# The end of each branch of a three-layer transformer kernel, run token tile by token tile

## The edit

A branch's last four weight blocks (`LEAD = 4`) go through token tile 0, then through token tile 1, in all six branches; in the MLPs the last up blocks are moved ahead of the last four down blocks, and the weight stream is stored in that order. The gated residual, the squares for the root of y and of x, and the final store run tile by tile, in halves of 512 columns. For the norm between layers 1 and 2, `norm_final` is multiplied in first (`ZN`) and the roots of both norms come from sums of squares of X and ZN. Some of the modulation vectors are summed as rows (`ada_rows`, up to four vectors into rows of two banks), copied by ScalarE, and turned by transposes; the others stay columns, and are placed between the transposes of tile 0 and tile 1. VectorE makes the low parts of the first two blocks of the next product, and GpSimd waits for the split of h before it goes on.

```diff
+LEAD = 4
-BY_DVE = [FIRST_CHUNK[name] + i for name, first, n in [("v", HIGHS, NKEYS + 2), ("mlp2", HIGHS, 64), ("mlp3", HIGHS, 64)]
-          for i in range(first, n)]
+BY_DVE = [FIRST_CHUNK[name] + i for name, first, n in [("wq", 0, 2), ("v", HIGHS, NKEYS + 2), ("mlp2", 0, 2), ("mlp2", HIGHS, 64 + 2),
+                                                    ("mlp3", 0, 2), ("mlp3", HIGHS, 64)] for i in range(first, n)]
...
             for t in range(TT):
-                sp.wait_ge(S["x_ready"], 7 * TT + t + 1 - TT)
-                sp.dma_start(a["out"][0, t * P:(t + 1) * P, :], X[:, t, :]).then_inc(S["stored"], 16)
+                for hf in range(2):
+                    sp.wait_ge(S["x_ready"], x_group(6, t, hf))
+                    sp.dma_start(a["out"][0, t * P:(t + 1) * P, cols[hf]], X[:, t, cols[hf]]).then_inc(S["stored"], 16)
...
+            def split_done(n):
+                pool.wait_ge(S["ht_by_dve"], 12 * (n + 1))
...
+            def ada_row_half(accs, bank, hf):
+                n = len(accs)
+                for v, acc in enumerate(accs):
+                    m = pe.matmul(banks[0:n, bank + hf, :], one_of[:, 5 - v:5 - v + n], acc[:, hf * 512:(hf + 1) * 512],
+                                  start=v == 0, stop=v == n - 1)
...
+            def ada_turned(n, call):
+
+                pe.wait_ge(S["ada_rows_taken"], ROW_CALLS.index(call) + 1)
+                for b in range(DB):
+                    m = pe.transpose(banks[:, SUM_BANK[call], b * n:(b + 1) * n], A(ADA_ROWS[call], D)[0:n, b * P:(b + 1) * P], ident[0:n, 0:n])
+                m.then_inc(S["ada_summed"], 1)
...
             def deep(name, chunks, cols, per=1, ready=None, y=None, rows_after=()):
 
-                for c in range(chunks):
+                lead = LEAD if y is not None else 0
+                for c in range(chunks - lead):
...
+                for t in range(TT if lead else 0):
+                    for k in range(chunks - lead, chunks):
+                        w = arrived_split(chunk[name] + k)
+                        if not t:
+                            ready(k)
+                        for hf in range(2):
+                            m = passes(y_part(t, hf), h_tile(k, t), columns_of(w, hf * 512, 512), False, k == DB - 1)
+                            if k == DB - 1 and not (t and hf):
+                                m.then_inc(S["y_part"], 1)
+                        if t:
+                            m.then_inc(S["chunk_used"], 1)
...
-            pe.wait_ge(S["ada_used"], ADA_BEFORE["layer2"] + 6 * DB)
-            ada_columns([A(first, D) for first in A_ACC2], 4)
...
-                for j in range(28, 31):
-                    up(c0 + 1 + 2 * j, o0 + 1 + j)
-                    down(c0 + 2 + 2 * j, j)
-                down(c0 + 63, 31, last=True)
-
-            norm_transpose(2)
+                for j in range(29, 32):
+                    up(c0 + 28 + j, o0 + j)
+                for t in range(TT):
+                    for j in range(32 - LEAD, 32):
+                        w = arrived_split(c0 + 32 + j)
+                        pe.wait_ge(S["hidden_ready"], h0 + j + 1)
+                        m = down_tile(w, j, t, False, j == 31)
+                        if t:
+                            m.then_inc(S["chunk_used"], 1)
+
+            layer2_rows = [A(first, D) for first in A_ACC2[2:]]
+
+            def summed_2():
+                ada_columns([A(first, D) for first in A_ACC2[:2]], 4)
+                pe.wait_ge(S["x_ready"], x_group(1, 1, 1))
+                ada_row_half(layer2_rows, 2, 0)
+            pe.wait_ge(S["gate_rows_taken"], 2)
+            norm_transpose(2, summed_2)
+            ada_row_half(layer2_rows, 2, 1)
...
-            pe.wait_ge(S["ada_used"], ADA_BEFORE["mlp2"] + 4 * DB)
-            ada_columns([A(first, D) for first in A_ACC3[2:]], 6)
-            norm_transpose(4)
+            norm_transpose(4, lambda: summed_3(ADA_BEFORE["mlp2"] + 4 * DB, (14, 17), 7))
...
+            def branch_end(k, first):
+
+                y_squares(k, 0)
+                used(first)
+                x_squares(4 + k, 0)
+                used(first + 1)
+                y_squares(k, 1)
+                used(first + 2)
+                x_squares(4 + k, 1)
+                scaled(3 + k)
+                used(first + 3)
...
-            def residual2(k):
+            def residual2(k, t):
 
                 dve.wait_ge(S["gate_rows_taken"], k + 3)
-                for t in range(TT):
-                    dve.wait_ge(S["y_rms"], TT * k + t + 1)
-                    at = 2 * (k % 2) + t
-                    r = small[:, 36 + at:37 + at]
-                    link(dve.reciprocal(r, small[:, 52 + at:53 + at]))
-                    link(dve.scalar_tensor_tensor(out=XN[:, t, :], in0=y_banks(t), scalar=r, in1=gate_rows(2 + k),
-                                                  op0=ALU.mult, op1=ALU.mult))
-                    dve.tensor_tensor(X[:, t, :], X[:, t, :], XN[:, t, :], ALU.add).then_inc(S["x_ready"], 1)
+                for hf in range(2):
+                    dve.wait_ge(S["y_sums"], 4 * k + 2 * t + hf + 1)
+                    dve.tensor_tensor(XN[:, t, cols[hf]], y_part(t, hf), gate_rows(2 + k)[:, cols[hf]], ALU.mult)\
+                        .then_inc(S["y_gated"], 1)
+                dve.wait_ge(S["y_rms"], TT * k + t + 1)
+                at = 2 * (k % 2) + t
+                r = small[:, 36 + at:37 + at]
+                link(dve.reciprocal(r, small[:, 52 + at:53 + at]))
+                for hf in range(2):
+                    dve.wait_ge(S["y_gated"], 4 * k + 2 * t + hf + 1)
+                    dve.scalar_tensor_tensor(out=X[:, t, cols[hf]], in0=XN[:, t, cols[hf]], scalar=r, in1=X[:, t, cols[hf]],
+                                             op0=ALU.mult, op1=ALU.add).then_inc(S["x_ready"], 1)
+
+            def branch_end(k, first):
+
+                for t in range(TT):
+                    residual2(k, t)
+                    x_bias(4 + k, t)
+                    if t == 0:
+                        low(first)
+                    norm(4 + k, t)
+                mod_columns([[12, 13], [14, 17], [15, 16]][k], 6 + k)
+                if k == 2:
+                    scale_column(5, branch_row(5))
+                low(first + 1)
+                shift_banks(3 + k)
```

More of the change, by code:

```diff
@@ L216 @@
 A_ACC2 = [(i + 1) * D for i in range(6)]
-A_ACC3 = [A_SPARE, A_WIN] + [A_Q - 512 + i * D for i in range(4)]
+A_ACC3 = {12: A_SPARE, 13: A_WIN, 15: A_WIN, 16: A_WIN + D, 14: A_WIN + 2 * D, 17: A_WIN + 3 * D}
+ADA_ORDER = [*range(14), 15, 16, 14, 17]
+ADA_ROWS = [A_Y, A_ACC + 5 * D, A_P, A_XN, A_P, A_P, A_P, A_P]
 ADA_BEFORE = dict(start=0, qk1=2 * DB, mixer1=3 * DB, out1=4 * DB, peer=5 * DB, layer2=6 * DB, mixer2=12 * DB, mlp2=14 * DB)
@@ L551, in columns_of, with chunk_blocks @@
                 return w[0][:, lo:lo + n], w[1][:, lo:lo + n]
-            def chunk_blocks(c, out, rhs, start=True, stop=True, more=0, ready=None, middle=None):
+            def chunk_blocks(c, out, rhs, more=0, ready=None, middle=None):
                 w = arrived_split(c, more)
@@ L559, in chunk_blocks @@
                         middle()
-                    m = passes(out, columns_of(w, k * P, P), rhs(k), start and k == 0, stop and k == DB - 1)
+                    m = passes(out, columns_of(w, k * P, P), rhs(k), k == 0, k == DB - 1)
                 m.then_inc(S["chunk_used"], 1)
@@ L570, in out_bank, with product @@
                 return banks[:, 6 + n % 2, 0:T]
-            def product(name, n, rhs, chunks_each=1, at=0, out0=0, between=lambda m: None, ready=None):
+            def product(name, n, rhs, ready, between=lambda m: None):
                 for m in range(n):
[L574 to L578, removed]
+                    chunk_blocks(chunk[name] + m, out_bank(OUTS[name] + m), rhs, ready=None if m else ready)
                     between(m)
@@ L720, in _ @@
             pe.wait_ge(S["ada_used"], ADA_BEFORE["qk1"])
-            ada_columns([ACC1[:, v, :] for v in range(2)], 0)
+            pe.wait_ge(S["rows_taken"], 1)
+            pe.wait_ge(S["one_ready"], 2)
+            ada_rows([ACC1[:, v, :] for v in range(2)], 0)
+            ada_turned(2, 0)
             pe.wait_ge(S["narrow_split"], 1)
-            pe.wait_ge(S["rows_taken"], 1)
             for t in range(TT):
@@ L810, in _, with expert @@
             v0 = chunk["v"]
-            def experts(j, first, last, more=0):
+            def expert(j, t, first, last, w):
+                x = gated(j)
+                for hf in range(2):
+                    m = passes(y_part(t, hf), (x[:, 0, tile[t]], x[:, 1, tile[t]]), columns_of(w, hf * 512, 512), first, last,
+                               skip_group_check=True)
+                    if last and not (t and hf):
+                        m.then_inc(S["y_part"], 1)
+                return m
@@ L813, in experts @@
+            def experts(j, first, more=0):
                 w = arrived_split(v0 + j, more)
```

(145 more changed lines are left out.)

322 lines of the change are left out of this document (202 added, 120 removed).

## The computation

```python
# layer 1
mod = silu(c) @ w_ada + b_ada
sh1, sc1, g1, sh2, sc2, g2 = split(mod, 6)
h = rms_norm(x, norm_attn) * (1 + sc1) + sh1
x = x + g1 * hybrid_mixer(h, w_in, w_out, rel_bias)        # ends in y @ w_out
h = rms_norm(x, norm_ffn) * (1 + sc2) + sh2
x = x + g2 * peer_ffn(h, peer_wq, peer_subkeys, peer_u, peer_v)   # 128 blocks of v
x = rms_norm(x, norm_final)
# layers 2 and 3, i = 0, 1
for i in range(2):
    sh1, sc1, g1, sh2, sc2, g2 = split(silu(c_2) @ ada_w[i] + ada_b[i], 6)
    h = rms_norm(x, norm_g[i, 0]) * (1 + sc1) + sh1
    y = nsa_mixer(h, ...) if i == 0 else swa_sink_mixer(h, ...)   # ends in o @ w_out
    x = x + (1 + g1) * rms_norm(y, norm_g[i, 1])
    h = rms_norm(x, norm_g[i, 2]) * (1 + sc2) + sh2
    y = relu(h @ w_up[i]) ** 2 @ w_down[i]
    x = x + (1 + g2) * rms_norm(y, norm_g[i, 3])
```

## The kernel as it stood

| | before |
|---|---|
| median of three executions | 1826.91 us |
| the profiled execution | 1827.69 us |
| its span | 1825.9 us |
| PE busy | 1707.1 us (93%) |
| PEld busy (weight loads, beside PE) | 1548.1 us (85%) |
| DVE busy | 1204.6 us (66%) |
| ACT busy | 908.5 us (50%) |
| POOL busy | 590.0 us (32%) |
| share of PE in the chain that ended last | 86% |

### One profiled run, no edit

One profiled execution on the slowest core, in us unless ns is written; L12 is line 12 of the kernel. 1 busy time (PEld: TensorE's weight loads), 2 busy tenths in 40 slices (PEclk: granted clock), 3 DMA queues, 4 the chain that ended last, 5 costly groups with the idle time before them and its releaser, 6 DMA issues.

```text
span 1825.9 us, 32527 instructions
## 1 busy us (share of the span) xinstructions
PE 1707.1 (93%) x11412; PEld 1548.1 (85%) x11412; DVE 1204.6 (66%) x2184; ACT 908.5 (50%) x1705; POOL 590.0 (32%) x238
## 2 busy tenths in 40 slices
PE   2998899999999998999999999988899989779998
PEld 2986799999999997888888889866799978669997
DVE  5456509689538974777778657367378886636665
ACT  1445444455479983444555543166544443554443
POOL 0780677989875553000000017120300014140000
PEclk8899899999999999999999979879899998989999
DMA  8663556656643336888887626433388862136663
GB/s 317 222 208 128 182 164 187 181 182 184 182 154 114 115 121 229 281 292 286 293 284 263 210 84 185 137 125 96 117 277 277 280 233 89 31 104 185 185 187 99
DMA packets 98280, 341.15 MB, mean 187 GB/s; under 512 B 12258, under 2 KB 16114, under 8 KB 98194
## 3 DMA queue, kind: packets, MB, share of 16 engines
q1 hardware_dynamic: 93842, 336.01, 56.5%
q10 hardware_dynamic: 4352, 4.02, 0.8%
HBM read 337.87 MB, written 1.07 MB: 186 GB/s over the span
## 4 chain that ended last, share of the span: by engine, by line
PE 86%; DVE 6%; DMA 3%; ACT 2%; issue 2%; ACTq 0%; SPq 0%; DVEq 0%
PE banks L546 24%; PE banks L547 24%; PE banks L548 24%; PE banks L794 3%; DMA arena<-in_ada 2%; PE banks L613 2%; DVE arena L1365 2%; PE banks L682 1%; PE banks L932 1%; PE banks L656 1%; DMA ada_ring<-in_ada 1%; PE banks L592 1%; PE banks L695 1%; ACT arena L1046 1%; DVE arena L1457 1%
## 5 line engine op out<-in xcount | busy, mean ns | idle before, releaser
L509 POOL TENSOR_TENSOR weights_low<-ring,weights_high 128x1024 fp32r<-128x1024 f32 x234 | 589.8, 2530 | 1037.4 <-ACT weights_high L1005 1037.1
L1005 ACT ACTIVATE weights_high<-ring 128x1024 fp32r<-128x1024 f32 x480 | 505.5, 1055 | 525.2 <-PE banks L548 496.0
L546 PE MATMUL banks<-ht_high,weights_high 128*128 128x256 f32 x2008 | 582.6, 290 | 10.2 <-DVE ht_low L1425 9.9
L547 PE MATMUL banks<-ht_low,weights_high 128*128 128x256 f32 x2008 | 572.4, 285 | 0.0
L548 PE MATMUL banks<-ht_high,weights_low 128*128 128x256 f32 x2008 | 571.9, 285 | 0.0
L546 PEld LDWEIGHTS banks<-ht_high,weights_high 128*128 128x128 f32 x2008 | 389.2, 194 | 15.9 <-issue 12.7
L547 PEld LDWEIGHTS banks<-ht_low,weights_high 128*128 128x128 f32 x2008 | 389.6, 194 | 2.8
L548 PEld LDWEIGHTS banks<-ht_high,weights_low 128*128 128x128 f32 x2008 | 388.9, 194 | 0.0
L1692 DVE TENSOR_TENSOR weights_low<-ring,weights_high 128x1024 fp32r<-128x1024 f32 x246 | 298.4, 1223 | 36.5 <-ACT weights_high L1005 32.8
L546 PE MATMUL banks<-weights_high,ga_parts 128*128 128x512 f32 x512 | 201.0, 393 | 8.4 <-DVE ga_parts L1687 8.3
L548 PE MATMUL banks<-weights_high,ga_parts 128*128 128x512 f32 x512 | 200.8, 392 | 0.0
(11 more groups left out here) (221 smaller groups left out, 2303.4 us busy)
## 6 DMA issues: line engine op xcount, KB each, us to landing
ring<-in_stream SPq DMA_DIRECT2D x490, 512.0 KB, 3.6
arena<-in_ada SPq DMA_DIRECT2D x88, 512.0 KB, 4.3
ada_ring<-in_ada SPq DMA_DIRECT2D x56, 512.0 KB, 4.4
arena<-bias_rows ACTq DMA_DIRECT2D x1, 2048.0 KB, 8.2
X<-in_x SPq DMA_DIRECT2D x1, 1024.0 KB, 6.2
out<-X SPq DMA_DIRECT2D x2, 512.0 KB, 2.6
arena<-arena ACTq DMA_DIRECT2D x8, 127.5 KB, 5.5
arena<-in_norm_final SPq DMA_DIRECT2D x1, 512.0 KB, 4.7
```

The lines of the kernel that those rows point to most:

```text
L509: pool.tensor_tensor(WL[:, c % SLOTS, :], ring[:, c % SLOTS, :], WH[:, c % HIGHS, :], ALU.subtract)\
L546: pe.matmul(out, wh, xh, start=start, stop=False, **kw)
L547: pe.matmul(out, wh, xl, start=False, stop=False, **kw)
L1005: act.activation(WH[:, c % HIGHS, :], ring[:, c % SLOTS, :], ACT.Copy).then_inc(S["high_ready"], 1)
```

## Measured

The kernel needs nearly the same time, 0.33% less.

Twenty executions of the changed kernel have a median of 1820.72 us, twenty of the kernel before on the same chips 1828.01 us. The ratio is 0.9967, with a 95% interval of 0.9955 to 0.9979: about 6 us less, where 29 us were forecast. The profiled span went from 1825.9 to 1818.1 us.

What follows compares the result with a forecast made beforehand. TensorE sets the pace in long stretches; at branch ends a chain through ScalarE, VectorE and TensorE's transposes does. Savings of 10 + 9 + 8 + 4 + 1 - 3 = 29 us give 1798 us, range 1787 to 1812 us.

Steps and rivals of the forecast that it cites:

- the two later output projections: Second and third output projection (the two attention ends): 4 us saved at each by working in tiles and halves.
- the overlap: Branch ends: part of VectorE's chain runs behind tile 0, whose residual runs while TensorE still works on tile 1.
- The sums of the modulation vectors hide behind VectorE: Ends of experts and first MLP: two vectors' column sums go between the tiles' transposes while VectorE works; 6.1 us at the experts.
- The first output projection gains 1 us: End of the first output projection: only 1 us saved, since VectorE waits there for a transfer of 5.21 us.
- The first MLP gains 9 us: First MLP: 6 us saved at its end, about 3 us ahead of it from moving the last up blocks forward.
- The experts gain 10 us: End of the experts: 18.27 us of column sums become two vectors' column sums and four vectors' row sums; 10 us saved.
- Nothing happens in the second mixer's input projection: Second mixer's input projection, to its compression: no term in the predicted sum; the forecast difference is listed as 0.
- The last store gains 4 us: Store at the kernel's end, from the squares at 1815.88 us to the span's end at 1825.9 us: 4 us saved.
- GpSimd delivers late at six ends: Rival, starts of stages: late low parts stall six ends by 7 us each, giving 1840 us; chance of slower 0.03.
- Three turns of rows cost 3 us, and the start costs nothing: Three extra row turns through ScalarE and TensorE cost about 3 us; at the start, row sums take about the same 7.00 us.

## Review

### Why the prediction was wrong

The forecast was 1798 us and a gain of 29 us; the change gained about 6 us (ratio 0.9967, 0.9955 to 0.9979). The direction held, and so did the sizes of three terms: the experts, the two later output projections together, and the last store. The terms of the first MLP and of the first output projection failed, and a stretch that the sum left out cost 4.5 us.

**The main cause.** The step that failed was the overlap: VectorE was to work on tile 0 while TensorE still works on tile 1. At the end of the first MLP the forecast put VectorE's wait for the last modulation weights at nothing, and at the first output projection it took that wait as a transfer of fixed length. At both ends VectorE first has to take the last partial sums of the modulation, and their loads stand in SyncE's single order behind ring loads. Holding the last four weight blocks until tile 1's pass holds those ring loads, and with them the modulation loads: at the MLP SyncE stood 7.1 us in one wait, and VectorE began on tile 0 at 1501.98 us, though TensorE had finished the whole branch at 1494.85 us. In the kernel before, VectorE had taken them by 1499.70 us, 3.9 us ahead of TensorE's last product. In the changed kernel there was nothing left to overlap, and the longer chain tile by tile came on top. With those modulation loads alone put ahead of the waiting ring loads the changed kernel took 1805.38 us, ratio 0.9896 (0.9842 to 0.9949), 13 us less than as it stood; part of that is that the last transfer took 3.28 us in place of 6.57 us. The same reordering in the kernel before gave 0.9985 (0.9962 to 1.0008). So about 13 of the missing 23 us were lost to this wait; the place of the column sums, next, accounts for about 8 more.

**The sums of the modulation vectors hide behind VectorE.** This held for the second and third output projection, where the stretch behind TensorE's last product fell from 14.4 to 9.6 and from 14.2 to 9.3 us, and TensorE, through with the sums, still waited 0.86 and 0.92 us for VectorE. The forecast was 4 us for each; it kept 3.69 us of transposes for tile 1, but those were the transposes of both tiles, and tile 1's took 1.98 us at the second output projection. It failed at the first output projection and the first MLP. Between the transposes of tile 0 and tile 1 the sums can't start before tile 0's norm is ready, and TensorE had idled 10.61 us and 12.26 us by then. Its clock was granted at 0.50 from 205 to 223 us and from 1500 to 1520 us, which is 1.2 GHz, and the 32 instructions took 6.6 us, where they took 3.7 us at the second output projection at a granted clock of 0.97, and tile 1's norm waited for TensorE 4.1 and 3.0 us. With the sums alone put ahead of tile 0's transposes the ratio was 0.9921 (0.9894 to 0.9948); with the loads moved too it was 0.9848 (0.9813 to 0.9883), 1800.69 us, close to what was forecast for the change. That this comes so near is partly luck: the end of the first MLP is then 4.3 us shorter than before, not 6, the first output projection 0.4 us, not 1, and terms that gave more than forecast make up for it.

**The first output projection gains 1 us.** It lost 7.3 us, from 15.7 to 23.0 us. The forecast saw the transfer that VectorE waits for, and took from it only that there is little to gain. VectorE began on tile 0 at 205.95 us, 5.7 us behind TensorE's last product, where it had been 3.1 us behind in the kernel before; the transfer took 6.74 us in place of 5.21 us. The forecast also didn't add what the new order puts behind that transfer: a low part of 1.22 us and a second wait for a root on VectorE, 6.6 us of sums on TensorE.

**The first MLP gains 9 us.** The branch itself took 6.5 us less, where 3 us were forecast, with the last up blocks in front: TensorE had waited 1.19 and 4.75 us for VectorE's hidden parts before its last two down blocks, and waited 0.44 us in the changed kernel. Its end was 7.1 us longer, not 6 us shorter. The net of the term is 0.6 us lost.

**The experts gain 10 us.** They gained 8.8 us, so the size was nearly right, but not all of its reason. Two vectors' sums were to hide behind VectorE, whose chain was to show; they took 3.90 us, stayed in the chain that ended last, and VectorE waited for TensorE. With both halves of the row sums moved behind tile 1's transposes the stretch stayed at 17.3 us against 16.8 us. What is left there is TensorE's own work, 15.87 us of the 16.76 us. Four vectors as rows cost 10 us: 6.42 us for the first eight instructions, at a granted clock of 0.54, and 3.6 us for the last eight, at 1.00. The 18.27 us of column sums in the kernel before ran at 0.56. At 1.00, 32 column sums of two vectors took 3.6 us there, at the second output projection. By these rows four vectors at the higher clock take an estimated 7.2 us in either form, so the gain here is in the clock and the overlap, and no run shows one in the row form itself.

**Nothing happens in the second mixer's input projection.** This wasn't in the sum at all, and it cost 4.5 us (77.7 to 82.3 us). The change defers a norm and gates to that stretch and lets GpSimd loose at its beginning, so that seven low parts run for 18.33 us without a gap. Beside them a piece of VectorE took 2.69 us that takes 0.75 us alone, the rotation fell behind, and TensorE waited 2.78 us. With GpSimd's wait removed, and the deferred norm left where it was, the stretch took 78.6 us. It also took 78.6 us with all row sums behind tile 1's transposes; there the deferred norm came sooner, and GpSimd too began 4.3 us sooner and ran with gaps. So GpSimd's run without a gap is the cause that the runs show; whether moving the norm alone would help is open. The Trainium skill, page SBUF — State Buffer, section Who interferes with whom, says that VectorE and GpSimd share a pair of ports as an exclusive lock. By that rule a piece of VectorE can wait for about one whole piece of GpSimd; the trace agrees, since 0.75 us grew by 1.94 us and a low part takes 2.4 us.

**The last store gains 4 us.** It gained 3.7 us, by halves of 512 columns and four smaller stores.

**GpSimd delivers late at six ends**, the rival for a slower kernel, did not happen to any such size: early in the stage behind the second and third output projection TensorE waited 0.44 and 1.23 us, and for VectorE's hidden part, not for a low part.

**Three turns of rows cost 3 us, and the start costs nothing.** No run separates these. At the start, row sums of 5.08 us stand in the chain in place of column sums of 7.00 us, and TensorE's last product of the first output projection came 1.4 us sooner. The stretches between the ends that are not named above were 3.4 us longer together, 1.8 us of it in the last MLP; their cause stays open.

### What to carry to other kernels

When a change lets one engine finish a stage earlier, ask what else the next engine in line is owed before it can begin. Loads that are issued in one order wait for each other: work that holds a buffer longer delays every load that stands behind the one that wants that buffer, also loads for something else. Filler work of an engine that runs in order belongs ahead of the wait that comes last, not behind it. Behind it, it adds to the path: here 7.1 us at two ends.

### What the runs showed of the hardware that was not expected

The same 32 instructions of column sums took 3.6 us directly behind TensorE's last product, at a granted clock of 1.00, and 6.4 to 7.0 us where the clock was granted at 0.50 to 0.53. The idle time ahead of the slow ones was not always long: 12.26 us at the end of the first MLP, but only 2.23 us at the first output projection with the modulation loads moved and the sums put ahead of tile 0's transposes. The transposes of one tile took 1.06 us when TensorE had idled for 0.89 us and 1.95 us after the long idle time.

VectorE's short pieces with two inputs in SBUF took 2.2 to 2.7 us beside GpSimd where 0.4 us is usual, and one of 128x8 took 2.14 us where 0.17 us is usual. The piece of the rotation with one input in a PSUM bank stayed at 0.41 to 0.42 us throughout. Such long pieces stand in the kernel before too (2.4 to 2.5 us), but there fewer of them come in a row. So a steady GpSimd costs VectorE most where its pieces are short.
